# Expert rows: the add of a row ahead of the piece of a later product on TensorE

**Profile.** The page is one execution under the profiler, slowest core; times in us unless marked ns, Lnnn a source line. Parts: engine busy times, 40 slices in busy tenths (PEclk is TensorE's granted clock), DMA queues, the critical chain, the costliest instruction groups (busy, mean ns, idle before and its releaser), DMA issues. The chain is left out here.

```text
span 2287.4 us, 21862 instructions
## 1 busy us (share of the span) xinstructions
PE 2055.9 (90%) x8173; PEld 1334.5 (58%) x8173; DVE 1292.9 (57%) x2030; ACT 813.3 (36%) x1767; POOL 267.9 (12%) x267
## 2 busy tenths in 40 slices
PE   8999999989988989877778898899878899999997
PEld 6888888844444444422223344444323898999886
DVE  6555565455555456545556555555645756575555
ACT  6455565222221221212222222122132555355553
POOL 0000000011121121112121112211211000000000
PEclk9999999999999999989999999999999999999999
DMA  7555556499999999999999999999999655466662
GB/s 244 155 167 165 166 196 246 152 417 427 428 427 427 428 427 425 426 427 415 423 412 429 427 428 427 428 422 429 412 429 400 210 157 174 129 204 198 185 198 77
DMA packets 90201, 729.90 MB, mean 319 GB/s; under 512 B 10448, under 2 KB 10704, under 8 KB 53104
## 3 DMA queue, kind: packets, MB, share of 16 engines
q0 software_dynamic: 36864, 536.89, 55.3%
q1 hardware_dynamic: 53232, 191.63, 25.8%
HBM read 724.28 MB, written 4.19 MB: 318 GB/s over the span
## 5 line engine op out<-in xcount | busy, mean ns | idle before, releaser
L1519 PE MATMUL bank<-ring,work 128*128 128x512 f32 x2048 | 965.9, 615 | 193.9 <-ACT work L1600 190.0
L1778 DVE CUSTOM_DVE_ANT_0 ring<-ring,mix_t 128x2048 f32<-128x2048 f32 x256 | 586.9, 2292 | 552.9 <-DMA ring<-in_peer_rows_dram,work 551.1
L1519 PEld LDWEIGHTS bank<-ring,work 128*128 128x128 f32 x2048 | 376.1, 193 | 705.9 <-issue 381.6
L490 DVE TENSOR_TENSOR ring_r<-ring,ring_r 128x1024 fp32r<-128x1024 f32 (+2 forms) x300 | 334.7, 1144 | 296.8 <-ACT ring_r L469 296.4
L1676 POOL DMA_INDIRECT ring<-in_peer_rows_dram,work x256 | 263.9, 1031 | 1491.5 <-PE bank L1519 951.7
L1596 ACT ACTIVATE work<-work 128x1 f32<-128x1 f32 x256 | 51.9, 203 | 950.9 <-DVE work L1778 950.9
L523 PE MATMUL bank<-ring_r,mix_r 128*128 128x512 f32 (+1 forms) x1152 | 364.1, 392 | 0.0
L469 ACT ACTIVATE ring_r<-ring 128x1024 fp32r<-128x1024 f32 (+2 forms) x300 | 289.0, 993 | 170.2 <-DMA ring<-in_w_out_dram 51.4
L523 PE MATMUL bank<-ring_r,act_r 128*128 128x512 f32 (+1 forms) x768 | 268.6, 383 | 0.0
L523 PEld LDWEIGHTS bank<-ring_r,mix_r 128*128 128x128 f32 x1152 | 214.6, 188 | 43.3 <-DVE ring_r L490 1.0
L520 PE MATMUL bank<-act_r,ring_r 128*128 128x256 f32 (+1 forms) x1136 | 217.1, 286 | 0.0
(11 more groups left out here) (402 smaller groups left out, 1243.5 us busy)
## 6 DMA issues: line engine op xcount, KB each, us to landing
ring<-in_w_in_dil_dram SPq DMA_DIRECT2D x72, 512.0 KB, 3.6
ring<-in_w_out_dram SPq DMA_DIRECT2D x64, 512.0 KB, 3.6
ring<-in_w_in_mo_dram SPq DMA_DIRECT2D x48, 384.0 KB, 3.5
h<-in_w_query_dram SPq DMA_DIRECT2D x15, 1024.0 KB, 11.6
ring<-in_w_in_gla_dram SPq DMA_DIRECT2D x24, 512.0 KB, 3.7
ring<-in_w_in_ml_oz_dram SPq DMA_DIRECT2D x24, 512.0 KB, 3.7
h<-in_xa_wkv_dram SPq DMA_DIRECT2D x8, 1024.0 KB, 21.8
ring<-in_w_in_lru_dram SPq DMA_DIRECT2D x16, 512.0 KB, 4.5
```

Source lines behind the costliest of these rows:

```text
L490: dve.tensor_tensor(low(c), raw(c), plain(high(c)), ALU.subtract).then_inc(k.weights_low, 1)
L1519: m = pe.matmul(B[c][:, :], diag[:, d % 2, :], slots[:, d % DEPTH, 1, c * 512:(c + 1) * 512], start=first, stop=last)
L1778: dve.tensor_tensor_reduce(row, row, xn[:, t, :], 1.0, 0.0, ALU.mult, ALU.add, dots[:, p, j:j + 1]) \
```

**Timings so far.**

| | us |
|---|---|
| median of 3 runs | 2286.93 (2286.65 to 2291.18) |
| profiled execution, its own time | 2289.18 |
| its span | 2287.4 |

**Computes.**

```
def peer_ffn(xn, w_query, sub_keys, expert_down, expert_up):
    xt = xn.reshape(T, D)                                # T = 256, D = 2048
    qry = (xt @ w_query).reshape(T, 8, 2, 128)           # 8 heads, two halves each
    sc = jnp.einsum('thcd,hckd->thck', qry, sub_keys)    # scores against 2 x 128 keys
    top_s, top_i = lax.top_k(sc, 16)
    ...                                                  # best 16 of the 16 x 16 sums
    idx = jnp.take_along_axis(cand_i, best_pos, axis=-1)
    gates = jax.nn.softmax(best_s, axis=-1)
    ...                                                  # K = 8 heads x 16 = 128 rows for each token
        u = expert_down[ib]
        act = jax.nn.gelu(jnp.einsum('tkd,td->tk', u, xb))
        vv = expert_up[ib]
        return jnp.einsum('tk,tkd->td', gb * act, vv)
```

```
    hm = rms_norm_2(mem, mem_norm_g)                     # 256 memory rows of width 2048
    k, v = jnp.split(hm @ wkv, 2, axis=-1)
```

**Change tried.** In each step of a unit, `add_row` is issued ahead of the piece of a later head's query, of the turning of the memory, or of the memory's keys and values. The turns of the next stage's norm, in the last unit, stay ahead of the add.

```
             for n in range(UNITS):
                 for j in range(K):
+                    if n == LAST and j in NORM_AT:
+                        pe.wait_ge(norm_diag, 1)
+                        norm.turn(k, pe, 0, NORM_AT.index(j)).then_inc(norm_turned, 1)
+                    add_row(n, j)
                     if n < PEER_H - 2:
                         query(n + 2, n % 2, [j])
                     if n == PEER_H + 1 and j % 2 == 0:
                         turn_memory(j // 2)
                     if 0 <= n - PEER_H - 2 < KV1 - KV0:
                         query(n - 2, n % 2, [j], of_memory=True)
-                    if n == LAST and j in NORM_AT:
-                        pe.wait_ge(norm_diag, 1)
-                        norm.turn(k, pe, 0, NORM_AT.index(j)).then_inc(norm_turned, 1)
-                    add_row(n, j)
                 if n < PEER_H - 2:
                     score(n + 2, n % 2)
```

More of the change, by code:

```diff
@@ L1558, in _ @@
                         query(n - 2, n % 2, [j], of_memory=True)
[L1559 to L1562, removed]
                 if n < PEER_H - 2:
```

**Outcome.** About level: a run takes 0.21% more time than it did.

The changed kernel takes 2292.81 us (median of 12 runs, 2290.94 to 2296.56) against 2288.57 us (12 runs, 2286.53 to 2291.18): a ratio of 1.0021, 95% interval 1.0013 to 1.0029. It is slower by 4.2 us in the medians. The profiled execution took 2292.41 us, its span is 2290.6.

The account below looks back on a forecast made before the run. The expert rows' transfers were taken to bind the kernel, 256 rows at 4.9 us each. About 1.8 us more at each of ten boundaries would be absorbed, so the time stays: 2287.5 us, range 2284 to 2293.

Parts of the forecast that it names:

- what bounds the stage: Expert stage: the transfers of the expert rows bind it, at 425 to 428 GB/s, 4.9 us a row.
- the place: Only the ends of the units differ; inside a unit one piece still lies between two adds, so nothing changes.
- The chain: Behind a unit's last add, piece (1.03 us), query copy (0.58) and scores come in series: about 1.8 us more per boundary.
- the slack: At unit boundaries, about 6.8 us of other work ahead of a gather; 3.3 instead of 1.5 used, so the delay is absorbed.
- The prediction's own way to slower: At the boundaries the queue runs dry, as starting a gather takes more of the 6.8 us: 2305 us.
- all ways to slower: Whole kernel: every outcome slower than within 0.2% of the time before, chance 0.14 together.
- ten ends: Unit boundaries, six with a query and four with memory keys and values; in the slower case each loses 1.8 us.

Follow-up runs that it names:

- the first four experiments: Changed kernel with every unit's last step put back (2290.27 us), only units 0 and 4 put back (2292.65), TensorE's waits filled (2292.10), three heads' weight loads moved (2302.37).

**Why the prediction was wrong.**

The forecast was no change, 2287.5 us; the kernel became slower, 2292.81 against 2288.57 us, a ratio of 1.0021 (1.0013 to 1.0029). That 2292.81 still lies in the stated range, 2284 to 2293, is owed to the width of the range: what was to be absorbed was not.

**The main cause.** The first six units each make a later head's query in 16 pieces of TensorE products. At their ends (the six query ends) the last piece, ScalarE's copy of the query and the scores now follow the last add one after another. So the next unit's first add comes late, the slot that it frees comes late, and the next gather of expert rows finds the DMA queue run dry where no other load is under way: behind unit 0 the rate fell from 423 to 335 GB/s for 15 us. With the last step of each unit put back in the old order, and all else as changed, the kernel took 2290.27 us, ratio 1.0000 (0.9991 to 1.0009). With it put back only in the units that make the memory's keys and values, the ratio stayed at 1.0022 (1.0013 to 1.0031). With it put back only in the units that make a query it was 1.0006 (0.9997 to 1.0015).

**Right: what bounds the stage, and the place.** The transfers bind it: 16 of the 21 slices from the 10th to the 30th of the page before are at 425 to 429 GB/s. (The other five, at 412 to 423, are more than "nearly all of the stage" allows.) No cost of the order inside a unit could be measured, and the ends of the units count. The chain was sized right as well: 1.8 us more, which makes 8.25 us between two gathers at the end of a query unit instead of 6.43, measured where TensorE's clock stayed full.

**The step that failed: the slack.** The prediction took a gather's landing time of 11.7 us, subtracted its own transfer of 4.9, and counted all 6.8 us between as work that can be used up before the queue is dry; 3.3 us would be absorbed. Measured, at most about 2 us are. At 8.25 us between two gathers, 3.35 above the 4.9 of one row's transfer, with TensorE's clock full, 1.5 us of transfer time were lost behind unit 0 and 1.3 behind unit 4: 1.9 and 2.1 us are absorbed. In other places it was less: behind unit 12 of the changed kernel 6.41 us between two gathers, 1.5 above the 4.9, lost 1.4. Much of the 6.8 us is no queue, but time that a gather needed beside its bytes even when little was ahead of it: the fastest gather of the kernel before landed in 9.2 us, the fastest of all profiles in 8.4, so by these at most 2.5 to 3.3 of the 11.7 us were a queue. The 9.2 stood in the row that held the 11.7, and the old order already used 1.5. The prediction's own way to slower named this step (starting a gather takes more of the 6.8 us than allowed); all ways to slower had a chance of 0.14.

**A term left out: TensorE's clock.** Behind the longer chain TensorE's clock was granted at half, and the next unit's first add took 5.1 to 5.4 us instead of 3.70 at five of the six query ends of the profiled execution. That turned 8.25 us between two gathers into up to 9.95. With extra products in those waits the add took 3.70 us at all six ends, and the rate behind the ends of units 0 and 4 was 381 and 379 GB/s, where the changed kernel had 335 and 340 and the kernel before 423 and 416. So in these profiles the chain lost 1.5 and 1.3 us there, and the half clock 1.6 and 1.4 more. All profiles together bear this out. Over 40 us around the late gather, at the 19 query ends with no load behind them, the rate was 412 to 428 GB/s with the last step in the old order and the clock full (6 ends, five of them at 422 or more), 406 to 414 with the new order and the clock full (6), 386 to 397 with the new order at half clock (5), and 390 and 402 with the last step in the old order at half clock (2).

**Part of that goes with a collision.** At half clock the late gather's issue on GpSimd falls into VectorE's next dot product. In the changed kernel's profile each of the 12 gathers whose issue began during a dot product and took longer than 1.3 us ended 0.8 us after that dot product. Behind unit 0 the issue took 1.80 us instead of 0.94. It took 1.8 to 2.1 us at all 14 query ends with the new order and the half clock, and 0.94 at the 14 with the new order and the full clock. That the issue waits for the dot product is read from these times and was not tested, nor was the loss by the later add separated from that by the longer issue. The times could not tell the kernel with the extra products (ratio 1.0015, 1.0006 to 1.0024) from the changed one, though the clock granted over its 11 runs was higher (0.988 on average against 0.985): the half clock's share is shown in the rates, not in the time.

**Too gloomy on the other side: ten ends.** The way to slower was priced at 1.8 us for each of ten ends. In the profile of the changed kernel only two of the six query ends lose, those of units 0 and 4. At the others a load of 2 MB or more (a later head's weights, the memory) is issued at that very moment and keeps the engines busy: behind unit 1 the changed kernel ran at 427 GB/s. With the weight loads of three ends moved to the middle of a unit, that stretch fell to 330 GB/s and the kernel took 2302.37 us, 9.6 us over the changed one. The four ends of the units that make the memory's keys and values have no scores in the chain and a shorter gap, 6.41 us; their cost stayed under what could be measured in the time, though one of them lost 1.4 us in the profile (388 GB/s behind unit 12, 429 before).

**What stays open.** That units 0 and 4 bear the loss of the query ends is read from profiles, one of each kernel; the times do not show it. With only these two put back the kernel took 2292.65 us, ratio 1.0014 (1.0005 to 1.0023), though nearly all of the loss should have come back if they bore it. With the last step in the old order these ends lose in some executions too: in that kernel's profile the stretch behind unit 4 ran at 364 GB/s at half clock, and at 347 in that of the kernel with all last steps put back; with the query units put back the stretch behind unit 0 ran at 383 at full clock. (In these kernels the next unit's first piece still follows its first add, and TensorE waits 1.84 us there instead of 0.97.) Nor do sums over one profile follow the times. The two ends lost 3.1 + 2.7 = 5.8 us in the profiled execution, but the medians differ by 4.2. And the stage's DMA idle time was 5.5 us both with the waits filled and with units 0 and 4 put back, at about 2292 us each, against 5.7 in the kernel before: their unit 7 met a full clock, and that of the kernel before did not.

**What to carry to other kernels.**

In a loop with a fixed number of slots, bytes over the bandwidth are not all that a transfer needs for itself. So the usual landing time less the fastest landing time of the same transfer is an upper estimate of its slack (2.5 us here, at most about 2 measured), and the landing time less the bytes' time is far too much (6.8). When two orders are the same inside a loop, look at its ends: a piece moved behind the last step puts everything that waits for its result in series, and what that costs depends on what else is in the queue at that moment. Loads that are issued at such an end hid a late gather here; moving them away made the kernel slower.

**What the runs showed of the hardware.**

TensorE's clock fell to half behind short waits, not always, and only at some of the ends: with the changed order the first add behind a query end ran at half clock, wholly or for most of it, in 14 of 22 ends of four profiles (waits of 0.69 and 1.84 us). With only the last step in the old order (one wait of 1.84 us) it did so in 4 of 14, in the kernel before (0.33 and 0.98 us, one of 1.84 behind unit 5) in 0 of 6, and with the waits filled (0.25 and 0.55 us left) in 0 of 6. The Trainium skill's page "TensorE: Matmul & The Clock Gate" says, in Part 1, "What's actually happening", that the throttled state is the default and that where the change of clock falls shifts from run to run. The traces agree with the second as far as they go: no run changed the order behind unit 7, and the first add there took 5.40 us in five of the eight profiles (367 GB/s and 3.0 us lost in that of the kernel before) and 3.70 in three (430 GB/s in that of the changed kernel); the first no run here shows. Where the transfers bind and a slot waits on TensorE, such a fall is of the size of the change that was measured (3.0 us against 4.2). It is a likely source of the spread of 4.7 us between runs of the kernel before: of the 27 runs beside the first four experiments, the 8 with a granted clock of 0.985 took 2290.3 us on average and the 8 with 0.987 took 2288.5.
